# RWKV-7 chunk recursion on one core: tiles of one chunk's 64 columns, products in pairs of 64 rows

## The chip, the core and the metric

The kernel runs on one core of one Trainium2 chip. The metric is the time of one execution on the device in microseconds; three runs of the kernel before gave 2412.66, 2418.5 and 2420.95 us, median 2418.5. Five engines work at once, each on its own list of instructions in order, and semaphores tie them together: PE (the matrix engine, with a row of its own, PEld, for weight loads), DVE (vector), ACT (scalar), POOL and SP, which here only issues transfers.

## What is computed

A hybrid decoder of two layers takes one step for a prompt of 256 tokens and for eight sampled sequences of four tokens. The stage that the change touches is the recursion of the time mixing in layer 0, for 16 heads of 64 features:

```python
def step(S, inp):
    r_t, w_t, k_t, v_t, kk_t, a_t = inp
    sa = jnp.einsum('bhvk,bhk->bhv', S, -kk_t)
    S = S * w_t[:, :, None, :] + sa[..., None] * (kk_t * a_t)[:, :, None, :] + v_t[..., None] * k_t[:, :, None, :]
    return S, jnp.einsum('bhvk,bhk->bhv', S, r_t)

seq = tuple(jnp.swapaxes(t, 0, 1) for t in (r, decay, k, v, kk, a))
S_T, y = lax.scan(step, wkv0.astype(f32), seq)
```

Everything else (projections, output, dense and expert feed-forward, attention) is the same in both kernels.

## The kernel before

The program is a row of stages; each ends when all engines have finished it. `stage_wkv` is the one changed, beside a few lines of `stage_rwkv_in` in which POOL makes constant masks while PE does the input projections.

**The prompt.** The 256 tokens are four chunks of `CH = 64`. In a chunk the recursion becomes matrix products: products of the scaled keys with the scaled receptances (tile `M`, four 64 x 64 matrices for each head and chunk), the inverse of a triangular 64 x 64 matrix, and then maps from one chunk's state to the next. Two chunks are laid side by side, so that a tile has 128 rows and 128 columns in which only two 64 x 64 blocks on the diagonal are not zero; `G.mask4` and `G.level` mask the rest. A group m (0 to 3) is eight heads of one such pair of chunks. It is worked off in two halves (`st`) of four heads.

**The levels.** The inverse is deepened in five levels. In each, PE multiplies `M` with the inverse so far (`residue`, L658, into `u_bank`), DVE masks the result into `U` (`mask_residue`, L865), PE multiplies again twice (`deepen`, L668 and L672), and ACT copies the results to `T` and `tt` (L942, L947). Around it lie, for the next group, `fill` (L627, L628: the products) with `mask_products` (L853) and `start_inverse` (L860, L861) on DVE; `first_inverse` (L652, a transpose); `abar` and `z` (L634, L645), `inverse_times` (L684); and, for the group before, `read_state` (L695; DVE adds it at L871), `own_output` (L704, L705), `state_map` (L713) and `state_add` (L723, L724). All of these but the levels share two banks, `side0` and `side1`, which are handed out in the order of `side_uses`: the n-th user gets bank n modulo 2, and PE waits (`reserve`) until the user two places before has been read and freed.

**The samples.** Between the masks DVE advances the eight sampled sequences: 144 operations of 128 x 1024 elements (`sample`, L831 to L847), seven after each pair of residue masks, the last four after the last level. Their operands come by 24 small transfers that SP issues at the start of the stage (L1014). The chunk states follow in `state_step` (L738, L879 to L884) and `state_output` (L749, L898), one chunk inside group 2, the last two in the tail of the stage. The tail begins when DVE has done all sample operations and the last `read_state`.

The order on every engine is written out by hand. On DVE the core of it is:

```python
for m in range(4):
    for l in range(1, 6):
        for st in range(2):
            mask_residue(m, l, st)
        if m and l == 1:
            read_state(m - 1)
...
        for n in range(PER_LEVEL):
            sample(PER_LEVEL * (5 * m + l - 1) + n)
```

Of the kernel before, what the change touches and what calls it, by code (L numbers as in the profile page):

```python
# [6 lines left out]
ALU = mybir.AluOpType  # L7
# [194 lines left out]
def stage_rwkv_in(nc, G, R, io, idle):  # L202

    with Scope(nc, "rin") as s:
# [35 lines left out]
        with nc.Block() as block:  # L240
# [39 lines left out]

            @block.sync
# [266 lines left out]
def side_uses():  # L548
# [8 lines left out]
    for i in range(8):  # L557
        use(("fill", 0, i))
    use(("abar", 0), ("z", 0))
    for m in range(4):  # L560
        if m:
            use(("h1", m - 1), ("y2", m - 1), ("m1", m - 1, 0), ("m1", m - 1, 1), ("m2", m - 1, 0), ("m2", m - 1, 1))
        if m < 3:
            for i in range(6):
                use(("fill", m + 1, i))
        if m == 2:
            use(("s", 1, 0), ("s", 1, 1))
        if m < 3:
            use(("fill", m + 1, 6), ("fill", m + 1, 7))
# [5 lines left out]
    use(("h1", 3), ("y2", 3), ("m1", 3, 0), ("m1", 3, 1), ("m2", 3, 0), ("m2", 3, 1))  # L575
# [5 lines left out]
def stage_wkv(nc, G, R, W, io, outer):  # L581

    W.y, W.ys = outer.sb("y", [P, 2, D]), outer.sb("y_sample", [P, DS, HD])
    with Scope(nc, "wkv") as s:
# [15 lines left out]
        tile = lambda p: slice(P * p, P * p + P)  # L600
        state = lambda ch: M2[:, 0] if ch == 1 else Sab[:, ch % 2]
# [17 lines left out]
        with nc.Block() as block:  # L619
            @block.tensor  # L620
            def _(pe):
                def fill(m, i):
                    key, p, c, q = ("fill", m, i), m // 2, 4 * (m % 2) + i // 2, i % 2
                    reserve(pe, key)
                    f = slice(HD * q, HD * q + HD)
                    rhs = W.ar[f, c, :, tile(p)]
                    nc.tensor.matmul(side_of(key)[:, 0:256], W.kt[f, c, tile(p)], rhs, start=True, stop=True)  # L627
                    nc.tensor.matmul(side_of(key)[:, 256:512], W.bt[f, c, tile(p)], rhs, start=True, stop=True).then_inc(side_mm, 1)  # L628
# [9 lines left out]
                def z(m):  # L638
                    key = ("z", m)
                    reserve(pe, key)  # L640
                    emptied(pe, ("fill", m, 6))
                    emptied(pe, ("fill", m, 7))
                    for i in range(8):
                        h = 8 * (m % 2) + i
                        last = nc.tensor.matmul(side_of(key)[:, HD * i:HD * i + HD], M[:, m % 2, i, 0, :],  # L645
                                                W.vt[:, m // 2, HD * h:HD * h + HD], start=True, stop=True)
                    last.then_inc(side_mm, 1)

                def first_inverse(m, st):
                    pe.wait_ge(first, 2 * m + st + 1)  # L650
                    for h in range(4):
                        last = nc.tensor.transpose(t_bank[st][:, P * h:P * h + P], tt[:, m % 2, 4 * st + h, :], G.ident[:, :])  # L652
                    last.then_inc(t_mm, 1)

                def residue(m, l, st):
                    pe.wait_ge(t_ev, 10 * m + 2 * (l - 1) + st + 1)
                    for h in range(4):
                        last = nc.tensor.matmul(u_bank[st][:, P * h:P * h + P], M[:, m % 2, 4 * st + h, 2, :], T[:, st, h, :],  # L658
                                                start=True, stop=True)
                    last.then_inc(u_mm, 1)  # L660

                def deepen(m, l, st):
# [3 lines left out]
                    if l < 5:  # L666
                        for h in range(4):
                            last = nc.tensor.matmul(t_bank[st][:, P * h:P * h + P], tt[:, m % 2, 4 * st + h, :], U[:, st, h, :],  # L668
                                                    start=True, stop=True)
                        last.then_inc(t_mm, 1)  # L670
                    for h in range(4):
                        last = nc.tensor.matmul(tt_bank[st][:, P * h:P * h + P], U[:, st, h, :], tt[:, m % 2, 4 * st + h, :],  # L672
                                                start=True, stop=True)
                    last.then_inc(tt_mm, 1)

                def inverse_times(m, st):
# [6 lines left out]
                    for h in range(4):  # L683
                        last = nc.tensor.matmul(o[:, h // 2, :, h % 2, :], tt[:, m % 2, 4 * st + h, :], AZ[:, 4 * st + h],  # L684
                                                start=True, stop=True)
                    last.then_inc(side_mm, 1)

                def read_state(m):
                    key = ("h1", m)
# [2647 lines left out]
```

## Time and profile before

| | |
|---|---|
| median of three runs | 2418.5 us |
| profiled execution | 2427.26 us |
| its span, first to last instruction | 2425.5 us |
| PE busy | 2084.4 us (86%) |
| DVE busy | 1496.0 us (62%) |
| ACT busy | 1100.6 us (45%) |
| granted clock of PE, mean | 0.895 of 2.4 GHz |
| first fill of the stage on PE to its last state copy on ACT | 240.9 to 518.5 us |

All rows of the trace are of the profiled execution, so a sum over them is held against its 2427.26 us. Shares of the whole span mix stages with different limits; the stage is 278 us of it and is read by stretches of its own. "PEclk" is the share of the full clock that PE was granted. An fp32 product appears as two instructions on PE.

### The profile page before, as it was taken

How to read it: one execution, taken by the hardware profiler on the slowest of the kernel's cores; microseconds unless marked ns; L12 is line 12 of the kernel's file. 1: busy time of each engine (PE TensorE's matmuls, PEld its weight loads, DVE VectorE, ACT ScalarE, POOL GpSimd, SP SyncE). 2: the span in 40 equal slices, each digit the busy share in tenths (PEclk: the TensorE clock that was granted, in tenths of full speed). 3: DMA queues.
4: the chain of work that ended last, by engine and by line, in shares of the span. 5: the costliest groups of instructions: out<-in, count | busy, mean ns of one | idle time of the engine just before them, and what ended most of it. 6: DMA issues, size and time to landing. Idle time of an engine off the chain costs nothing. (4 is left out here: it accounts for less than half of the span.)

```text
span 2425.5 us, 30046 instructions
## 1 busy us (share of the span) xinstructions
PE 2084.4 (86%) x11680; PEld 1686.3 (70%) x11681; DVE 1496.0 (62%) x2086; ACT 1100.6 (45%) x1672; POOL 75.2 (3%) x110
## 2 busy tenths in 40 slices
PE   6976798756999788998975688669999999999997
PEld 4754788755999665555764466558888888888886
DVE  4125899863443205775126555258888888988985
ACT  3113132212343115775125344046777777777773
POOL 4000000000000000000010000000000000000000
PEclk8996789858999898998856798869999999999999
DMA  5100100022544536541011178369999999999992
GB/s 199 70 0 5 44 1 1 1 111 83 168 166 157 184 146 203 208 148 23 16 77 63 56 318 253 105 215 332 361 357 358 366 354 365 355 359 367 352 356 84
DMA packets 291220, 448.00 MB, mean 185 GB/s; under 512 B 41880, under 2 KB 254088, under 8 KB 288626
## 3 DMA queue, kind: packets, MB, share of 16 engines
q1 hardware_dynamic: 287324, 374.61, 45.9%
q0 software_dynamic: 3456, 71.30, 7.2%
q8 instruction: 95, 1.56, 0.3%
q14 instruction: 51, 0.42, 0.1%
q10 hardware_dynamic: 294, 0.11, 0.0%
HBM read 438.53 MB, written 14.85 MB: 187 GB/s over the span
## 5 line engine op out<-in xcount | busy, mean ns | idle before, releaser
L2866 DVE TENSOR_TENSOR moe.w_gate_up_lo<-mw.raw,moe.w_gate_up_hi 128x2048 fp32r<-128x2048 f32 x176 | 402.9, 2290 | 87.7 <-ACT moe.w_gate_up_hi L2809 86.6
L2809 ACT CAST moe.w_gate_up_hi<-mw.raw 128x2048 fp32r<-128x2048 f32 x176 | 337.8, 1920 | 115.6 <-PE moe.b L1120 111.2
L1118 PE MATMUL moe.b<-moe.w_gate_up_hi,moe.x_block_hi 128*128 128x512 f32 x704 | 284.0, 403 | 1.4 <-DVE moe.x_block_lo L2866 1.4
L1120 PE MATMUL moe.b<-moe.w_gate_up_hi,moe.x_block_lo 128*128 128x512 f32 x704 | 276.2, 392 | 0.0
L1119 PE MATMUL moe.b<-moe.w_gate_up_lo,moe.x_block_hi 128*128 128x512 f32 x704 | 275.5, 391 | 0.0
L2866 DVE TENSOR_TENSOR moe.w_down_lo<-mw.raw,moe.w_down_hi 128x2048 fp32r<-128x2048 f32 x88 | 201.3, 2288 | 14.3 <-ACT moe.w_down_hi L2815 14.3
L2815 ACT CAST moe.w_down_hi<-mw.raw 128x2048 fp32r<-128x2048 f32 x88 | 168.3, 1913 | 47.0 <-PE moe.b L1120 45.6
L1542 DVE COPY cmp.rows_t<-cmp.b 64x256 f32<-64x256 f32 (+1 forms) x288 | 114.1, 396 | 69.6 <-PE cmp.b L1507 66.2
L1118 PEld LDWEIGHTS moe.b<-moe.w_gate_up_hi,moe.x_block_hi 128*128 128x128 f32 x704 | 133.2, 189 | 29.7 <-DVE moe.x_block_lo L2866 1.8
L1120 PEld LDWEIGHTS moe.b<-moe.w_gate_up_hi,moe.x_block_lo 128*128 128x128 f32 x704 | 132.9, 189 | 28.5
L1119 PEld LDWEIGHTS moe.b<-moe.w_gate_up_lo,moe.x_block_hi 128*128 128x128 f32 x704 | 133.1, 189 | 27.9
L1118 PE MATMUL moe.b<-moe.w_down_hi,moe.hidden_t_hi 128*128 128x512 f32 x352 | 145.9, 414 | 1.7 <-DVE moe.hidden_t_lo L2866 1.7
L1530 PE MATMUL cmp.b<-cmp.rows_t,cw.w 128*128 128x512 f32 (+1 forms) x288 | 141.3, 578 | 0.3 <-issue 0.3
L1120 PE MATMUL moe.b<-moe.w_down_hi,moe.hidden_t_lo 128*128 128x512 f32 x352 | 138.4, 393 | 0.0
L1119 PE MATMUL moe.b<-moe.w_down_lo,moe.hidden_t_hi 128*128 128x512 f32 x352 | 137.4, 390 | 0.0
L1542 ACT COPY cmp.rows_t<-cmp.b 64x256 f32<-64x256 f32 (+1 forms) x288 | 99.7, 346 | 59.8 <-PE cmp.b L1507 56.9
L1118 PE MATMUL ffn.b<-ffn.xn_hi,ffn.w_hi 128*128 128x288 f32 x352 | 104.9, 298 | 16.6 <-DVE ffn.w_lo L1233 16.6
L1233 DVE TENSOR_TENSOR ffn.w_lo<-ffn.w,ffn.w_hi 128x4096 fp32r<-128x4096 f32 (+1 forms) x17 | 73.0, 4300 | 67.0 <-ACT ffn.w_hi L1207 67.0
L1119 PE MATMUL ffn.b<-ffn.xn_lo,ffn.w_hi 128*128 128x288 f32 x352 | 104.4, 297 | 0.0
L1120 PE MATMUL ffn.b<-ffn.xn_hi,ffn.w_lo 128*128 128x288 f32 x352 | 104.1, 296 | 0.0
L362 PE MATMUL rin.b<-rin.xm,rin.w_rkv 128*128 128x288 f32 x384 | 93.4, 406 | 0.0
L362 PEld LDWEIGHTS rin.b<-rin.xm,rin.w_rkv 128*128 128x128 f32 x384 | 72.9, 190 | 20.4 <-issue 0.4
(583 smaller groups left out, 3943.3 us busy)
## 6 DMA issues: line engine op xcount, KB each, us to landing
mw.raw<-in_moe_w_gate SPq DMA_DIRECT2D x176, 512.0 KB, 5.9
mw.raw<-in_moe_w_up SPq DMA_DIRECT2D x176, 512.0 KB, 7.9
mw.raw<-in_moe_w_down SPq DMA_DIRECT2D x176, 512.0 KB, 6.8
rin.w_rkv<-in_rw_w_rkv SPq DMA_DIRECT2D x3, 4096.0 KB, 17.2
ffn.w<-in_ffn_w_gate SPq DMA_DIRECT2D x11, 1024.0 KB, 5.2
ffn.w<-in_ffn_w_up SPq DMA_DIRECT2D x11, 1024.0 KB, 7.6
ffn.w<-in_ffn_w_down SPq DMA_DIRECT2D x10, 1024.0 KB, 6.9
out_win_kv_sample<-in_state_win_kv SPq DMA_DIRECT2D x1, 8128.0 KB
```

Source lines behind the costliest of these rows:

```text
L362: last = nc.tensor.matmul(b[:, 0:NT], big[:, (n - 3) % 2, k, P * c:P * c + P], xm[:, n % 2, k, :], start=(k == 0), stop=(k == DC - 1))
L1118: nc.tensor.matmul(out, w_hi, x_hi, start=start, stop=False)
L1119: nc.tensor.matmul(out, w_hi, x_lo, start=False, stop=False)
L1120: return nc.tensor.matmul(out, w_lo, x_hi, start=False, stop=stop)
L1233: nc.vector.tensor_tensor(WL[:, n % 2, 0:size(n)], w, WH[:, n % 2, 0:size(n)], ALU.subtract).then_inc(ready, 1)
L1530: last = nc.tensor.matmul(o, w1[:, x, i].rearrange("p j h -> p (j h)"), XT[:, x, i, :, 0:m], start=(i == 0), stop=(i == PAIRS - 1))
L1542: last = copy(packed[HD * h:HD * h + HD, q], turned_rows[HD * q:HD * q + HD, h])
L2809: nc.scalar.copy(wgu_hi[:, h % 3], raw_gu(t, x)).then_inc(gu_high, 1)
L2815: nc.scalar.copy(wd_hi[:, t % 2], raw_d(t)).then_inc(d_high, 1)
L2866: return nc.vector.tensor_tensor(out, x, high, ALU.subtract)
```

## The change

`tt`, `T`, `U` and `M` hold 64 columns in place of 128: rows 0 to 63 of a tile belong to the first chunk of the pair, rows 64 to 127 to the second, and the columns are those of the row's own chunk. The masks follow: at the end of `stage_rwkv_in` four copies on POOL put the lower diagonal block of `G.mask4` and `G.level` into columns 0 to 63, and `G.level[:, 6]` becomes the identity of each half. Each product of 128 rows becomes two products of 64 rows, one from rows 0 to 63 into partitions 0 to 63 and one from rows 64 to 127 into partitions 64 to 127 of the same bank. `first_inverse` becomes a product with the identity. A `fill` makes four heads (two of each q, each q with a bank of its own) in 16 products of 64 x 64 with 128 columns, where eight of 64 x 128 with 256 columns stood, and stands behind level 3 or 4. `read_state` takes both side banks, one for each chunk. Nothing is left out of the result.

```diff
+                first, second = slice(0, CH), slice(CH, P)
+                nc.gpsimd.tensor_copy(G.mask4[second, :, first], G.mask4[second, :, second])
+                nc.gpsimd.tensor_copy(G.level[second, 0:6, first], G.level[second, 0:6, second])
+                nc.gpsimd.tensor_copy(G.level[first, 6, first], G.ident[first, first])
+                nc.gpsimd.tensor_copy(G.level[second, 6, first], G.ident[second, second])
...
-            use(("h1", m - 1), ("y2", m - 1), ("m1", m - 1, 0), ("m1", m - 1, 1), ("m2", m - 1, 0), ("m2", m - 1, 1))
+            use(("h1", m - 1, 0), ("h1", m - 1, 1), ("y2", m - 1), ("m1", m - 1, 0), ("m1", m - 1, 1), ("m2", m - 1, 0), ("m2", m - 1, 1))
...
-        tt, T, U = s.sb("inv_t", [P, 2, 8, P]), s.sb("inv", [P, 2, 4, P]), s.sb("u", [P, 2, 4, P])
+        tt, T, U = s.sb("inv_t", [P, 2, 8, CH]), s.sb("inv", [P, 2, 4, CH]), s.sb("u", [P, 2, 4, CH])
...
-        M, Ss = s.sb("products", [P, 2, 8, 4, P]), s.sb("state_sample", [P, HD, HD])
+        M, Ss = s.sb("products", [P, 2, 8, 4, CH]), s.sb("state_sample", [P, HD, HD], side="right")
...
+        chunks = tuple(slice(CH * j, CH * j + CH) for j in range(2))
...
+                def fill(m, y):
+                    for q in range(2):
+                        reserve(pe, ("fill", m, y, q))
+                    for n, src in enumerate((W.kt, W.bt)):
+                        for cc in range(2):
+                            for q in range(2):
+                                for j in range(2):
+                                    f, c = slice(HD * q, HD * q + HD), 4 * (m % 2) + 2 * y + cc
+                                    ts = slice(P * (m // 2) + CH * j, P * (m // 2) + CH * j + CH)
+                                    at = 256 * cc + P * n
+                                    o = side_of(("fill", m, y, q))[chunks[j], at:at + P].rearrange("s (a t) -> s a t", a=2)
+                                    last = nc.tensor.matmul(o, src[f, c, ts], W.ar[f, c, :, ts], start=True, stop=True)
...
                 def residue(m, l, st):
                     pe.wait_ge(t_ev, 10 * m + 2 * (l - 1) + st + 1)
                     for h in range(4):
-                        last = nc.tensor.matmul(u_bank[st][:, P * h:P * h + P], M[:, m % 2, 4 * st + h, 2, :], T[:, st, h, :],
-                                                start=True, stop=True)
+                        for r in chunks:
+                            last = nc.tensor.matmul(u_bank[st][r, CH * h:CH * h + CH], M[r, m % 2, 4 * st + h, 2, :],
+                                                    T[r, st, h, :], start=True, stop=True)
                     last.then_inc(u_mm, 1)
...
                 def own_output(m):
...
+                        for r in chunks:
+                            nc.tensor.matmul(side_of(key)[r, HD * i:HD * i + HD], M[r, m % 2, i, 3, :],
+                                             Gt[r, i // 2, 1, i % 2, :], start=True, stop=False)
+                        for r in chunks:
+                            last = nc.tensor.matmul(side_of(key)[r, HD * i:HD * i + HD], M[r, m % 2, i, 1, :],
+                                                    W.vt[r, m // 2, HD * h:HD * h + HD], start=False, stop=True)
...
-                        if m < 3 and l == 3:
-                            fill(m + 1, 0)
-                            fill(m + 1, 1)
-                        if m < 3 and l == 4:
-                            fill(m + 1, 4)
-                            fill(m + 1, 5)
+                        if m < 3 and l in (3, 4):
+                            fill(m + 1, l - 3)
...
+                def mask_products(m, y):
+                    for q in range(2):
+                        key = ("fill", m, y, q)
+                        filled(dve, key)
+                        free(op(M[:, m % 2, 4 * y + q:4 * y + 4:2], side_of(key)[:, :].rearrange("p (i a t) -> p i a t", i=2, a=4),
+                                G.mask4[:, :, 0:CH].unsqueeze(1).to_broadcast([P, 2, 4, CH]), ALU.mult), key)
...
                 def read_state(m):
-                    key = ("h1", m)
-                    filled(dve, key)
-                    r = W.ar[:, 4 * (m % 2):4 * (m % 2) + 4, 1, tile(m // 2)]
-                    free(op(r, r, side_of(key)[:, :].rearrange("p (c t) -> p c t", c=4), ALU.add), key)
+                    for j in range(2):
+                        key, lo = ("h1", m, j), P * (m // 2) + CH * j
+                        filled(dve, key)
+                        r = W.ar[:, 4 * (m % 2):4 * (m % 2) + 4, 1, lo:lo + CH]
+                        free(op(r, r, side_of(key)[:, 0:4 * CH].rearrange("p (c t) -> p c t", c=4), ALU.add), key)
```

`z`, `deepen`, `inverse_times` and PE's `read_state` are split in the same way as `residue`; the copies on ACT take 256 columns in place of 512.

**DVE, group 0 from level 4 to level 5.** L853 and L871 mask the products of the next group, L865 and L883 the residue, L860/L861 and L878/L879 start an inverse, the others are sample operations. Before:

```order
L833 TENSOR_REDUCE wkv.sa_sample<-wkv.outer 128x16 [waits wkv.sample_ops]
L853 TENSOR_TENSOR wkv.products<-wkv.side,masks.mask_products 128x512 [waits wkv.side_products] x2
L865 TENSOR_TENSOR wkv.u<-wkv.u,masks.level 128x512 [waits wkv.u_products] x2
L853 TENSOR_TENSOR wkv.products<-wkv.side,masks.mask_products 128x512 [waits wkv.side_products] x2
L860 TENSOR_TENSOR wkv.products<-wkv.products,g.ident 128x4x128 [waits wkv.side_free1,wkv.side_free0]
L861 TENSOR_TENSOR wkv.inv_t<-wkv.products,masks.level 128x512 [waits wkv.dve_step]
```

With the change:

```order
L850 TENSOR_REDUCE wkv.sa_sample<-wkv.outer 128x16 [waits wkv.sample_ops]
L871 TENSOR_TENSOR wkv.products<-wkv.side,masks.mask_products 128x2x256 [waits wkv.side_products] x2
L883 TENSOR_TENSOR wkv.u<-wkv.u,masks.level 128x256 [waits wkv.u_products] x2
L878 TENSOR_TENSOR wkv.products<-wkv.products,masks.level 128x4x64 [waits wkv.side_free1,wkv.side_free0]
L879 TENSOR_TENSOR wkv.inv_t<-wkv.products,masks.level 128x256 [waits wkv.dve_step]
```

Two product masks ahead of the residue masks now do what four did, and the inverse starts right behind the residue masks, which are half as long.

**PE, the end of group 3.** The state read (L695, L717), the own output (L704 and L705, L727 and L730) and the first state map (L713, L739), with the side bank that each writes. Before:

```order
L695 MATMUL wkv.side0<-wkv.products,wkv.g 64x128 [waits wkv.side_free1,wkv.side_free0]
L695 MATMUL wkv.side0<-wkv.products,wkv.g 64x128 x7
L704 MATMUL wkv.side1<-wkv.g,wkv.products 128x64 [waits wkv.side_free1]
L705 MATMUL wkv.side1<-rw.vt,wkv.products 128x64
...
L713 MATMUL wkv.side0<-rw.bht,wkv.g 128x128 [waits wkv.side_free0]
L713 MATMUL wkv.side0<-rw.bht,wkv.g 128x128 x3
```

With the change:

```order
L717 MATMUL wkv.side1<-wkv.products,wkv.g 64x64 [waits wkv.side_free1,wkv.side_free0]
L717 MATMUL wkv.side1<-wkv.products,wkv.g 64x64
L717 MATMUL wkv.side0<-wkv.products,wkv.g 64x64 x2
...
L727 MATMUL wkv.side1<-wkv.g,wkv.products 64x64 [waits wkv.side_free1]
L727 MATMUL wkv.side1<-wkv.g,wkv.products 64x64
L730 MATMUL wkv.side1<-rw.vt,wkv.products 64x64 x2
...
L739 MATMUL wkv.side0<-rw.bht,wkv.g 128x128 [waits wkv.side_free0]
L739 MATMUL wkv.side0<-rw.bht,wkv.g 128x128 x3
```

The own output wrote the bank that the state read had not used; now it writes a bank that holds half of the state read.

## Rows read from the trace of the kernel before

**Rows 1.** Windows: stretch in us, its length, busy us (instructions) of each engine, granted clock.

```profile
261.00:314.70 53.70, 42.63 (x277) 38.94 (x276) 52.47 (x55) 13.11 (x23) 0.00 (x0) 0.81 0.00 1
314.70:370.00 55.30, 49.53 (x399) 45.86 (x398) 54.10 (x59) 17.31 (x33) 0.00 (x0) 0.94 0.00 1
370.00:441.30 71.30, 56.65 (x462) 52.40 (x460) 58.33 (x66) 17.50 (x33) 0.00 (x0) 0.86 0.00 1
493.50:517.50 24.00, 23.88 (x184) 22.51 (x184) 8.16 (x12) 3.00 (x9) 0.00 (x0) 0.50 0.01 2
...
423.30:425.10 1.80, 1.80 (x33) 1.76 (x32) 1.77 (x3) 0.59 (x1) 0.00 (x0) 1.00 0.00 0
```

**Rows 2.** Timeline: start, us, engine; SP's transfers of the samples, DVE's first sample.

```profile
241.28 18.41 SPq L1014 DMA_DIRECT2D rw.sv<-der.work  x24
...
261.06 2.36 DVE L831 TENSOR_TENSOR wkv.outer<-wkv.state_sample,rw.sv 128x1024 f32<-128x1024 f32 x2 [1.49 <-DMA rw.sv<-der.work]
```

**Rows 3.** Groups by line, DVE: busy us, mean ns of one, idle before and releaser.

```profile
L865 DVE TENSOR_TENSOR wkv.u<-wkv.u,masks.level 128x512 f32<-128x512 f32 x40 | 26.1, 682 | 16.8 <-PE wkv.u L658 16.7
```

**Rows 4.** Timeline, DVE: masks and sample operations back to back.

```profile
300.76 1.28 DVE L853 TENSOR_TENSOR wkv.products<-wkv.side,masks.mask_products 128x512 f32<-128x512 f32 x2
301.96 1.27 DVE L865 TENSOR_TENSOR wkv.u<-wkv.u,masks.level 128x512 f32<-128x512 f32 x2
...
308.61 2.35 DVE L843 TENSOR_TENSOR wkv.state_sample<-wkv.state_sample,wkv.outer 128x1024 f32<-128x1024 f32 x2
310.88 2.35 DVE L845 TENSOR_TENSOR wkv.outer<-wkv.state_sample,rw.sv 128x1024 f32<-128x1024 f32 x2
```

**Rows 5.** Timeline, DVE in the stage before: operations of 256 elements.

```profile
225.03 0.41 DVE L472 TENSOR_TENSOR der.work<-rw.kt,rw.wc 128x256 f32<-128x256 f32 x1
225.37 0.41 DVE L471 TENSOR_TENSOR der.work<-rw.bt,rw.wc 128x256 f32<-128x256 f32 x1
```

**Rows 6.** Timeline, DVE around the state step of group 2.

```profile
414.46 0.68 DVE L884 TENSOR_TENSOR wkv.state<-wkv.state_decayed,wkv.side 64x512 f32<-64x512 f32 x1 [0.21 <-PE wkv.side L738]
...
421.44 0.69 DVE L853 TENSOR_TENSOR wkv.products<-wkv.side,masks.mask_products 128x512 f32<-128x512 f32 x1 [1.31 <-PE wkv.side L628]
```

**Rows 7.** Timeline, PE and DVE at the end of group 2.

```profile
432.97 2.07 PE L684 MATMUL wkv.side<-wkv.a_and_z,wkv.inv_t 128*128 128x128 f32 x8 [7.17 <-DVE rw.y L898]
...
441.27 0.69 DVE L865 TENSOR_TENSOR wkv.u<-wkv.u,masks.level 128x512 f32<-128x512 f32 x1 [7.75 <-PE wkv.u L658]
```

**Rows 8.** Timeline, PE: full width, then the column halves of the state read.

```profile
313.56 2.00 PE L658 MATMUL wkv.u<-wkv.inv,wkv.products 128*128 128x128 f32 x16
315.49 1.09 PE L695 MATMUL wkv.side<-wkv.products,wkv.g 128*64 128x128 f32 x16
316.52 0.43 PE L704 MATMUL wkv.side<-wkv.g,wkv.products 128*128 128x64 f32 x2
```

**Rows 9.** Timeline, PE: products of 64 x 64, one quarter at a time.

```profile
423.32 1.90 PE L749 MATMUL wkv.side<-wkv.m,rw.ar 64*64 64x64 f32 x32
```

**Rows 10.** Timeline, PE: fills of two heads, two row halves, two banks.

```profile
404.77 0.71 PE L627 MATMUL wkv.side<-rw.ar,rw.kt 64*128 64x256 f32 x4
405.30 0.60 PE L628 MATMUL wkv.side<-rw.ar,rw.bt 64*128 64x256 f32 x4
```

**Rows 11.** Timeline, ACT and PE where the tail begins.

```profile
490.72 0.59 ACT L951 COPY rw.y<-wkv.side 128x512 f32<-128x512 f32 x1 [4.99 <-PE wkv.side L705]
493.52 3.09 PE L713 MATMUL wkv.side<-rw.bht,wkv.g 64*128 64x128 f32 x16 [2.84 <-DVE rw.ar L871]
496.43 0.79 PE L723 MATMUL wkv.side<-wkv.g,rw.bht 64*128 64x128 f32 x2
...
502.87 3.30 PE L738 MATMUL wkv.side<-wkv.state,wkv.m 64*64 64x64 f32 x32
```

**Rows 12.** The page's span in 40 slices of 60.6 us, busy tenths: PE and POOL.

```profile
PE   6976798756999788998975688669999999999997
...
POOL 4000000000000000000010000000000000000000
```

More of the change, by code:

```diff
@@ L555, in use @@
             uses[name] = len(uses)
-    for i in range(8):
-        use(("fill", 0, i))
+    for y in range(2):
+        use(("fill", 0, y, 0), ("fill", 0, y, 1))
     use(("abar", 0), ("z", 0))
@@ L621, in _ @@
             def _(pe):
[L622 to L628, printed above, removed]
+                def fill(m, y):
[10 more added lines that the diff above has]
+                                    last = nc.tensor.matmul(o, src[f, c, ts], W.ar[f, c, :, ts], start=True, stop=True)
+                                if n == 1 and cc == 1:
+                                    last.then_inc(side_mm, 1)
                 def abar(m):
@@ L651, in first_inverse @@
                     for h in range(4):
[L652 removed]
+                        for r in chunks:
+                            last = nc.tensor.matmul(t_bank[st][r, CH * h:CH * h + CH], tt[r, m % 2, 4 * st + h, :],
+                                                    G.level[r, 6, 0:CH], start=True, stop=True)
                     last.then_inc(t_mm, 1)
@@ L746, in state_output @@
                         for m in (2 * (ch // 2), 2 * (ch // 2) + 1):
-                            emptied(pe, ("h1", m))
+                            for j in range(2):
+                                emptied(pe, ("h1", m, j))
                         for c in range(DC):
@@ L751, in state_output @@
                         last.then_inc(side_mm, 1)
-                for i in range(8):
-                    fill(0, i)
+                for y in range(2):
+                    fill(0, y)
                 abar(0)
@@ L856, in start_inverse @@
                 def start_inverse(m, st):
                     at = M[:, m % 2, 4 * st:4 * st + 4, 2, :]
-                    emptied(dve, ("fill", m, 4 * st + 2))
-                    emptied(dve, ("fill", m, 4 * st + 3))
-                    step(op(at, at, four(G.ident[:, :]), ALU.add))
-                    op(tt[:, m % 2, 4 * st:4 * st + 4, :], at, four(G.level[:, 0, :]), ALU.mult).then_inc(first, 1)
+                    for q in range(2):
+                        emptied(dve, ("fill", m, st, q))
@@ L863, in mask_residue @@
+                    step(op(at, at, four(G.level[:, 6, 0:CH]), ALU.add))
+                    op(tt[:, m % 2, 4 * st:4 * st + 4, :], at, four(G.level[:, 0, 0:CH]), ALU.mult).then_inc(first, 1)
                 def mask_residue(m, l, st):
                     dve.wait_ge(u_mm, 10 * m + 2 * (l - 1) + st + 1)
-                    op(U[:, st], u_bank[st][:, :].rearrange("p (h t) -> p h t", h=4), four(G.level[:, l, :]), ALU.mult).then_inc(um, 1)
+                    op(U[:, st], u_bank[st][:, 0:4 * CH].rearrange("p (h t) -> p h t", h=4), four(G.level[:, l, 0:CH]),
+                       ALU.mult).then_inc(um, 1)
```

97 lines of the change are left out of this document (40 added, 57 removed).

## The prediction

> **What bounds it now.** The change touches one stage of the program, the chunk recursion of the time mixing, so I read first where that stage lies and which engine is full in it. The windows view [rows 1] has a stretch for each of the groups 0 to 2 and one for the tail (493.5 to 517.5); group 3 lies between them. DVE is busy 52.5 of 53.7, 54.1 of 55.3 and 58.3 of 71.3 us, PE 43 to 57. So DVE sets the pace of the groups, with a gap in the third. In the tail PE is busy 23.9 of 24.0 us and DVE 8.2: there PE sets the end. In the head, before 261 us, neither does: the first sample operation starts at 261.06, and what it waited for is the transfer of the sample rows, which the SP queue issues in 24 pieces over 18.4 us [rows 2].
>
> The sample operations on DVE don't change. The masking of the recursion does: 40 masks of the residue, 32 of the products, 8 and 8 operations that start an inverse, all of 512 elements a partition and 0.68 to 0.69 us each (the costliest line is in [rows 3], the others' 0.68 to 0.69 in [rows 4, 6]). Instructions of one engine overlap a little, so what counts on a full DVE is the step from start to start: two masks start at 300.76, the next pair at 301.96, so 0.60 us each; two sample operations start 2.27 us before the next two, 1.135 each [rows 4]. A 256-element operation of the stage before has a step of 0.335 us (225.03 to 225.37) [rows 5].
>
> **The change on DVE.** Half of each 128-column tile was another chunk's and always zero; it is gone.
> - Residue masks: 40 stay, with 256 elements in place of 512. Two lie in the head, where the transfer of [rows 2] hides them. 38 x (0.60 - 0.335) = 10.1 us.
> - Product masks: 32 become 16 of 512 elements, now written with a stride; I leave them at 0.60. Eight of the 32 lie in the head, so 12 of 24 go: 7.2 us.
> - Starting an inverse: 12 operations outside the head x 0.265 = 3.2 us.
> - Adding the read state: one 512-element operation per group becomes two of 256, three groups on the path: 3 x (0.67 - 0.60) = 0.2 us lost.
>
> Sum: 20.3 us less DVE work where DVE is the bound. The bounds: 0, if PE becomes the pace (a rival below), and 20.3 itself.
>
> **In the third stretch** DVE is idle 13 us. Around the state step it has five waits, from 0.21 us for the state products to 1.31 for two fills that stand behind the residue products on PE [rows 6]: from 414.25, where the first begins, to 421.44, where the last ends, stand four operations of 0.69 us, so 4.4 us are waits. The fills have moved ahead of this place, and the residue products get shorter. I keep 1.7 of it, so 2.6 us are won (between 0 and 3.6, for the state products stay). The long wait ahead of the next group, which ends at 441.27, hangs on a PE sequence that starts at 432.97 when DVE frees a bank: the two products of the inverse with 128 moving columns, two transposes, Z, the first residue [rows 7]. The ones with 128 columns need as many columns as before; only Z and the residue shrink. Between 0 and 2 us; I take 0.5.
>
> **The change on PE** has to be priced because a faster DVE needs it. At the full clock, 8 fp32 products of 128 rows and 128 columns (16 instructions, two for each) take until the next starts 1.93 us, 0.24 each [rows 8]. In their place stand 16 products of 64 x 64 with 64 columns. In one quarter of the array 32 such instructions took 1.90 us at the full clock [rows 9] and 3.30 in the tail at half of it [rows 11], 0.058 and 0.103 each. If the two quarters of a pair work at once, a pair of products (four instructions) costs 2 x 0.058 = 0.12 us; one behind the other, 4 x 0.058 = 0.23. No row of before shows two quarters on a diagonal writing one bank. The nearest are the two column halves of the state read, which write one bank from the same rows: 8 products of 128 columns between 315.49 and 316.52, 0.13 each, against 0.24 for full width [rows 8]: they do run abreast. And the fills of two heads, from different rows into different banks, start together: four fp32 products with 256 columns in 1.13 us, 0.28 each against the 0.48 that twice the 128-column price would be [rows 10]. I take 0.12 a pair, nearest to the column halves. Per level PE then has 24 pairs, 2.9 us, beside a DVE level of 2 x 0.335 + 7 x 1.135 = 8.6 us, so PE follows.
>
> The Trainium skill speaks against it: its page "TensorEngine Tiling (Array Packing)", section "Gotcha 1: PSUM Pressure", says that different row tiles cannot access the same PSUM bank at the same time, and the pairs here do that. No run here shows it yet; by it the sum would be that of the serial rival below.
>
> **The price on PE's clock.** A lighter PE is granted less clock. The groups show 0.81 to 0.94, and 0.50 in the tail, where PE was busy all the time but with 64-row products alone [rows 1]. Its two levels, 2.4 and 1.2 GHz, stand there as 1.00 (423.3 to 425.1) and 0.50 (the tail). At half clock a pair is 0.21 us. Level 3 of a group then holds 24 pairs (5.0), 16 state products of 64 rows with 128 columns at 0.40 (6.4; from 496.43 to 502.87 there are 16 [rows 11]) and a fill of 16 products, two abreast (3.4): 14.8 against 8.6 us. Level 1 holds the work of 48 pairs and a short wait, 10.9 against 9.3, and the way from level 5 to the next group some 12 against 8.7. All of it at half clock would cost 2 x 6.2 + 2.8 (the last group has no fill) + 3 x 1.6 + 2 x 3.3 = 27 us, at the full clock nothing. A group that falls behind keeps PE busy with pairs on both row halves, as the full-width products of before did. I take 3 us.
>
> **A new wait in the tail.** The state read now fills both side banks, so the group's own output, which used the other bank, must wait until DVE has added the first half. For the last group DVE does that only behind all sample operations. Before, the own output ended under them: ACT copied it at 490.72, and PE, idle for 2.84 us until DVE had added the state read, began the state map at 493.52 [rows 11]. Now 16 products of each kind, 16 pairs, stand ahead of the state map: 1.9 us at the full clock, 3.4 at half. Behind them 8 + 16 products of the maps cost 0.40 at half clock; if the pairs bring the clock up, these save up to 24 x 0.2 = 4.8 us. Ends: +3.4 and 1.9 - 4.8 = -2.9. I take +2, since the tail of before stayed at half clock to its end. The Trainium skill's page "TensorE: Matmul & The Clock Gate", Part 1, has the clock follow how busy PE is; the tail's rows, busy and at half clock, disagree, and by the page alone this term would be -2.9 and the sum 5 us better.
>
> **At nothing:** four copies on POOL behind its other masks. POOL works in the first slice of the span and then not before the 21st, and PE goes on with the projections of that stage through the next two [rows 12]; without that cover some 2 us. The ACT copies of half size: ACT waits for PE throughout.
>
> **Sum:** -20.3 - 2.6 - 0.5 + 3 + 2 = -18.4, so 18 us. The profiled execution took 2427.3 us (its span 2425.5) and would take 2409. It stands 8.8 above the median 2418.5 of the runs; what follows is sequential, so I carry the 18 us over: **2400.5 us**. Its own range takes the terms' ends together where they can meet: 2393 to 2411.
>
> **Rivals.**
> 1. *PE falls back to half clock and takes the pace.* For it: the tail of before, and PE at 42.6 of 53.7 us with a clock of 0.81 already in group 0. Against it: 0.94 in group 1, where PE has most to do. Wholly at half clock the cost is 27 + 3.4 against 23 won, so 2426; half of it gives 2414. Chance 0.19: no change 0.13, slower 0.06.
> 2. *The quarters of a pair don't run at once.* Each pair then costs 0.23 us, as much as the full-width product, and the own output and the products of the inverse up to twice that of before. With 64 rows at a time the clock is that of the tail: 576 pairs x 4 x 0.103 = 237 us, the 32 pairs with 128 columns 27, the maps, fills and state steps some 80: about 345 us in place of 277. It decides where a level's PE work passes DVE's 8.6 us: 24 x 0.41 = 9.9 alone is over. Slower: some 2487. For it nothing in the rows; against it the column halves. Chance 0.08.
> 3. *No wait is added and the clock holds* (tail -2.9, new idle 0): 2392. It lies in the forecast's side, chance 0.15 of the whole.
>
> My forecast and rival 3 share the remaining 0.73, of which about 0.01 is within 0.3%. 0.3%, 7 us, is about what a measurement of this kernel can tell from no change. Range 2390 to 2420: below it lies a tenth, above it the serial rival and the worst of rival 1. Faster 0.72, no change 0.14, slower 0.14.
>
> **What would show it.** In the profile after: residue masks of 0.40 to 0.43 us and 16 product masks of some 0.68; residue products (a group of 16 pairs) within 1.1 us at full clock, starts of a pair's instructions a few ns apart; the first sample operation still at 261; PE idle ahead of the own output of group 3, ended by DVE's state read; the stage some 18 us shorter, ahead of an unchanged rest. It is wrong if the pairs' starts are evenly 58 ns or more apart, if DVE idles before residue masks for more than 5 us in groups 1 and 2, or if the product masks with their stride cost 1 us.

## The result and the profile after

The changed kernel takes 2385.7 us (median of 4 runs, 2382.9 to 2387.7) against 2415.6 for the kernel before (four runs; the forecast started from 2418.5, the median of three of them): ratio 0.9875, 95% interval 0.9857 to 0.9893, so 26 to 35 us faster. A second set of runs gave 0.9878 (0.9857 to 0.9898). Forecast were 18 us and 2400.5; the direction was right, the size too small, and the time lies below the range.

The profiled execution took 2387.7 us (span 2385.9). Between the two profiles lie 39.6 us: 0.7 ahead of the stage, 6.1 behind it in work that did not change, and 32.7 in the stage; the medians moved by 29.9. To see where, I cut the stage at the first sample operation and at the four DVE additions of a state read. Windows view of the kernel before (stretch, length, busy us of PE, PEld, DVE, ACT, POOL, granted clock), groups 0 to 3 and the tail:

```profile
261.00:316.60 55.60, 44.53 (x300) 40.55 (x298) 53.85 (x57) 13.11 (x23) 0.00 (x0) 0.82 0.00 1
316.60:371.80 55.20, 49.43 (x397) 45.76 (x397) 54.08 (x58) 17.31 (x33) 0.00 (x0) 0.94 0.00 1
371.80:443.20 71.40, 56.74 (x461) 52.50 (x462) 58.32 (x64) 17.50 (x33) 0.00 (x0) 0.86 0.00 1
443.20:492.80 49.60, 40.94 (x352) 39.61 (x352) 49.60 (x49) 15.84 (x30) 0.00 (x0) 0.97 0.00 1
492.80:517.40 24.60, 23.88 (x184) 22.51 (x184) 8.83 (x14) 2.93 (x8) 0.00 (x0) 0.50 0.01 2
```

and of the changed kernel:

```profile
259.10:306.10 47.00, 25.70 (x548) 24.73 (x548) 46.87 (x53) 8.20 (x20) 0.00 (x0) 0.66 0.01 1
306.10:353.70 47.60, 33.80 (x756) 32.45 (x756) 47.53 (x56) 13.11 (x33) 0.00 (x0) 0.82 0.01 2
353.70:413.60 59.90, 39.87 (x820) 37.98 (x820) 52.00 (x62) 13.10 (x33) 0.00 (x0) 0.80 0.01 2
413.60:461.10 47.50, 27.60 (x594) 26.40 (x592) 47.47 (x49) 11.29 (x29) 0.00 (x0) 0.83 0.01 2
461.10:484.00 22.90, 21.07 (x248) 19.71 (x248) 8.93 (x15) 3.52 (x10) 0.00 (x0) 0.72 0.01 2
```

PE is busy 19 us less in group 0 and the clock it is granted is *lower* than before (0.66 to 0.83 against 0.82 to 0.97). Yet DVE, busy 46.9 of 47.0 us, waits for it less. The table splits the stage (DVE steps from start to start, summed over its timeline, and its idle time between them; the tail ends with the last state output on DVE).

| | before | after | measured | forecast |
|---|---|---|---|---|
| head, stage start to first sample | 20.2 | 18.9 | -1.2 | 0 |
| DVE's steps of the recursion, groups 0 to 3 | 14.1, 14.4, 18.6, 5.4 | 7.2, 7.9, 12.2, 3.3 | -21.9 | -20.3 |
| DVE idle, groups 0 and 1 | 1.7, 1.1 | 0.1, 0.1 | -2.6 | +3 (clock) |
| DVE idle, group 2 | 13.1 | 7.9 | -5.2 | -3.1 |
| tail | 23.5 | 21.7 | -1.8 | +2 |
| sum | | | -32.7 | -18.4 |

The sample operations stay at 39.7 us a group (44.2 in group 3, which has the last four). The DVE operations that answer to [rows 3, 4], groups by line:

```profile
L883 DVE TENSOR_TENSOR wkv.u<-wkv.u,masks.level 128x256 f32<-128x256 f32 x40 | 15.2, 415 | 10.9 <-PE wkv.u L675 10.7
L871 DVE TENSOR_TENSOR wkv.products<-wkv.side,masks.mask_products 128x512 f32<-128x512 f32 x16 | 10.2, 681 | 16.2 <-PE wkv.side L638 16.2
```

The residue masks cost 415 ns in place of 682, 0.33 from start to start; the strided product masks are as long as before, half as many.

A level of 48 products without other PE work, timeline of PE at the full clock; it answers to [rows 8, 9]:

```profile
431.29 0.68 PE L686 MATMUL wkv.t<-wkv.u,wkv.inv_t 64*64 64x64 f32 x16 [0.64 <-DVE wkv.u L883]
431.81 0.63 PE L691 MATMUL wkv.tt<-wkv.inv_t,wkv.u 64*64 64x64 f32 x16
432.27 0.63 PE L686 MATMUL wkv.t<-wkv.u,wkv.inv_t 64*64 64x64 f32 x16
432.74 0.63 PE L691 MATMUL wkv.tt<-wkv.inv_t,wkv.u 64*64 64x64 f32 x16
433.21 1.10 PE L675 MATMUL wkv.u<-wkv.inv,wkv.products 64*64 64x64 f32 x32
```

16 instructions start every 0.46 to 0.52 us, 0.03 each, where one quarter alone needed 0.059. Taken one by one, the instructions of the two quarters of a pair start some 6 ns apart and the next two some 52 ns later, so two take as long as one did in a single quarter: the two quarters of a pair are at work at once, into one bank. The 24 pairs take 2.8 us; I had 2.9. In group 2 (timeline, PE and DVE, to hold beside [rows 6, 7]):

```profile
394.18 0.69 DVE L904 TENSOR_TENSOR wkv.state<-wkv.state_decayed,wkv.side 64x512 f32<-64x512 f32 x1 [0.59 <-PE wkv.side L764]
395.04 0.42 DVE L883 TENSOR_TENSOR wkv.u<-wkv.u,masks.level 128x256 f32<-128x256 f32 x1 [0.17 <-PE wkv.u L675]
...
405.82 1.97 PE L704 MATMUL wkv.side<-wkv.a_and_z,wkv.inv_t 64*64 64x128 f32 x16 [6.58 <-DVE rw.y L918]
...
412.70 0.89 DVE L883 TENSOR_TENSOR wkv.u<-wkv.u,masks.level 128x256 f32<-128x256 f32 x2 [6.33 <-PE wkv.u L675]
```

The waits around the state step are down from 4.4 to 1.4 us, the long one from 7.75 to 6.33. In the head, the first sample operation still waits for the transfers, 7.6 us now in place of 1.5 [rows 2]; their issue took 17.2 us in place of 18.4 (timeline, SP and DVE):

```profile
240.60 17.20 SPq L1024 DMA_DIRECT2D rw.sv<-der.work  x24
...
259.16 2.36 DVE L848 TENSOR_TENSOR wkv.outer<-wkv.state_sample,rw.sv 128x1024 f32<-128x1024 f32 x2 [7.62 <-DMA rw.sv<-der.work]
```

The head's shorter recursion is therefore worth nothing yet. Last, the clock. Group 1 by levels, then the tail by its parts (own output; maps and additions; first state step and output; second), windows view:

```profile
305.40:314.00 8.60, 6.93 (x204) 6.53 (x195) 8.60 (x12) 3.33 (x9) 0.00 (x0) 1.00 0.01 2
314.00:322.60 8.60, 7.42 (x126) 7.36 (x127) 8.60 (x10) 2.33 (x7) 0.00 (x0) 0.80 0.01 2
322.60:332.20 9.60, 4.30 (x132) 3.97 (x130) 9.60 (x11) 2.22 (x6) 0.00 (x0) 0.99 0.01 2
332.20:342.80 10.60, 6.29 (x128) 6.16 (x128) 10.56 (x14) 1.49 (x4) 0.00 (x0) 0.66 0.01 2
342.80:353.00 10.20, 8.76 (x176) 8.34 (x180) 10.17 (x13) 3.74 (x8) 0.00 (x0) 0.70 0.02 4
...
461.60:465.10 3.50, 3.50 (x64) 3.49 (x64) 0.27 (x1) 0.00 (x0) 0.00 (x0) 0.50 0.02 5
465.10:470.60 5.50, 5.43 (x53) 5.05 (x49) 0.00 (x0) 2.78 (x7) 0.00 (x0) 1.00 0.00 0
470.60:475.80 5.20, 3.98 (x65) 3.85 (x64) 3.43 (x5) 0.73 (x2) 0.00 (x0) 0.95 0.00 0
475.80:482.10 6.30, 6.30 (x67) 6.14 (x67) 4.03 (x6) 0.00 (x0) 0.00 (x0) 0.50 0.02 4
```

The full clock stands mostly in levels 1 to 3, which carry the state read, the own output, the maps and the additions as well as their pairs; the half clock in levels 4 and 5, behind 5.9 and 4.3 us in which PE waited for a mask. DVE is busy throughout either. In the tail the forecast wait is there (timeline, PE: the own output):

```profile
461.60 0.48 PE L727 MATMUL wkv.side<-wkv.g,wkv.products 64*64 64x64 f32 x4 [7.40 <-DVE rw.ar L891]
```

The own output costs 3.5 us at half clock, and behind it the clock comes up and the maps and additions take 5.5 us where they took 9.3 [rows 11].

### The profile page after: what moved, and what is told of

It is laid out like the page before. It is cut to its first block and busy times, and to the rows that moved or that the text cites. A ratio compares the mean times of both kernels' runs of the same rounds, so it can differ in the third digit from the quotient of the medians.

```text
span 2385.9 us, 32938 instructions
## 1 busy us (share of the span) xinstructions
PE 2009.3 (84%) x13120; PEld 1623.5 (68%) x13121; DVE 1470.6 (62%) x2074; ACT 1083.0 (45%) x1672; POOL 76.0 (3%) x114
## 5 line engine op out<-in xcount | busy, mean ns | idle before, releaser
L368 PEld LDWEIGHTS rin.b<-rin.xm,rin.w_rkv 128*128 128x128 f32 x384 | 73.0, 190 | 20.3 <-issue 0.4
```

What stands on the lines that cost most here:

```text
L368: last = nc.tensor.matmul(b[:, 0:NT], big[:, (n - 3) % 2, k, P * c:P * c + P], xm[:, n % 2, k, :], start=(k == 0), stop=(k == DC - 1))
```

## Experiments

Each was timed against the kernel before on the same chip; in brackets the 95% interval of the ratio. The changed kernel stands at 0.9875 and 0.9878. A difference in us is one of medians of different sets, in which the changed kernel alone moved by 3.2 us; where that is too coarse, the length of the stage in the profiles decides.

**DVE as wide as before.** The residue masks write 512 elements again.

```diff
-op(U[:, st], u_bank[st][:, 0:4*CH] as (4, CH), level, mult)
+op(UU[:, st], the same broadcast to (2, 4, CH), level, mult)      # U = UU[:, :, 0]
```

> The changed kernel with residue masks of 512 elements again (the 256 written twice, side by side), all else as it is; PE's products stay pairs. Theory A (DVE is the pace of every group and each mask counts with its step): 38 x 0.27 = 10.2 us more, total 2396, steps of 0.60 us in the trace and no new wait. Theory B (part of the gain of the narrower masks is hidden behind PE): under 6 us more.

2394.9 us, 0.9911 (0.9893 to 0.9929): 9.2 more; first sample to last output 233.4 us in place of 223.7. No new wait. Theory A: with pairs on PE, each DVE step counts in full.

**DVE's part alone, on the kernel before.**

```diff
-op(U[:, st], u_bank[st], level, mult)
+n = P if m == 0 and l == 1 else CH
+op(U[:, st, :, 0:n], u_bank[st][:, :, 0:n], level[:, 0:n], mult)  # products, inverse: n = CH from m = 2
```

> The kernel before, with DVE's part of the change alone: residue masks from the second level on, and the product masks and inverse starts of groups 2 and 3, are done on 256 elements (columns 0 to 63 of each tile); the other half of the columns is not masked, which leaves out that part of the computation. PE keeps its products of 128 rows and 128 columns. DVE work falls by 38 x 0.265 + 16 x 0.265 + 8 x 0.265 = 16.4 us. Theory A (the gain needs both: with full-width products PE is already as late as DVE in group 1, where it is busy 50.5 of 56.3 us at a clock of 0.94): only part comes, 5 to 11 us under the kernel before, and DVE's idle time ahead of residue masks grows in groups 1 and 2. Theory B (DVE alone sets the pace): 16 us under the kernel before, some 2400.

2405.5 us, 0.9951 (0.9934 to 0.9968): 12.2 under the kernel before, between the two theories. DVE's steps fell by 16.0 us, and its idle time rose by 3.3 (group 1 from 1.1 to 2.5, group 2 from 13.1 to 14.8). So full-width PE follows a faster DVE most of the way, at a clock of 0.97 in group 1 (windows):

```profile
314.60:365.70 51.10, 47.88 (x397) 44.63 (x398) 48.60 (x59) 17.30 (x33) 0.00 (x0) 0.97 0.00 1
```

What the rest of the change adds, the lighter PE and the fills that moved, is a turn of sign: waits that grew by 3.3 us here shrank by 7.8 in the changed kernel.

**Quarter by quarter.** Same products, other order.

```diff
-for h in range(4):
-    for r in chunks:
+for r in chunks:
+    for h in range(4):
```

> The pairs of the residue, the two inverse products, the first inverse and the products of the inverse are issued quarter by quarter: four products of one quarter, then four of the other, so that no two stand abreast. In the changed kernel's profile a pair takes 0.115 us at the full clock; 24 pairs a level. Theory A (the pairs run abreast, and that is what keeps PE behind DVE): each level costs PE 24 x 0.115 = 2.8 us more at the full clock. PE's idle time in group 1 is 0.8, 2.1, 0.8, 5.9 and 4.3 us ahead of its five levels, so three levels of groups 1 to 3 run over by 2.0, 0.7 and 2.0: some 15 us more, about 2400, if the clock stays. Theory B (products of one quarter alone are granted half the clock, as the 64-row products in the tail of the kernel before): 24 x 0.41 = 9.9 us a level, over DVE's 8.6, and PE sets the pace everywhere: 60 to 110 us more, DVE idle ahead of every residue mask, granted clock 0.5 to 0.6. Theory C (the quarters write one bank and never ran at once): no change, 2386.

2390.6 us, 0.9900 (0.9873 to 0.9927); the stage is 5.3 us longer, between theories C and A, and the trace says why (timeline, PE):

```profile
323.93 0.79 PE L686 MATMUL wkv.t<-wkv.u,wkv.inv_t 64*64 64x64 f32 x13 [1.34 <-DVE wkv.u L883]
324.50 0.27 PE L691 MATMUL wkv.tt<-wkv.inv_t,wkv.u 64*64 64x64 f32 x1
324.55 0.22 PE L686 MATMUL wkv.t<-wkv.u,wkv.inv_t 64*64 64x64 f32 x1
324.61 0.26 PE L691 MATMUL wkv.tt<-wkv.inv_t,wkv.u 64*64 64x64 f32 x1
```

Products of the next group, which sit on the first quarter, start among those of the second. Taken one by one, the instructions of the first quarter, while they are alone, start 58 to 59 ns apart behind the first, and once the second quarter has begun many come in couples 3 to 7 ns apart. The edit did not take the concurrency away, so it doesn't price it; that the pairs run abreast rests on these starts and on those above.

**Every pair twice.** PE gets the work that half clock would mean, DVE none.

```diff
-for h in range(4):
+for h in (0, 1, 2, 3) * 2:        # residue, t, tt
```

> Every pair of the residue and of the two products of the inverse is issued twice in a row into the same place, so a level's 24 pairs cost PE 5.6 us at the full clock in place of 2.8 (a level without other work took 2.80 in the changed kernel), as much as the pairs alone would at half clock. DVE work is unchanged. Theory A (PE was hidden with room: 0.8, 2.1 and 0.8 us ahead of the three levels of a group that carry other PE work, 4 and more ahead of the two others, and the clock stays up where PE is full): these three run over by 2.0, 0.7 and 2.0 in groups 1 to 3, group 0 by nothing, some 15 us more, about 2400. Theory B (the prediction's price: all PE work at half the speed costs up to 27 us, the pairs' share of it most): 20 us and more, and DVE idle ahead of masks in every level, group 0 too. Theory C (a busier PE is granted more clock and takes all of it back): under 5 us.

2391.4 us, 0.9908 (0.9891 to 0.9924): 5.7 more; in the stage 227.2 us in place of 223.7, 3.5 more. Windows of its groups 0 to 3:

```profile
258.20:306.30 48.10, 32.42 (x900) 31.44 (x900) 47.29 (x54) 8.21 (x20) 0.00 (x0) 0.82 0.01 2
306.30:354.90 48.60, 43.74 (x1204) 42.53 (x1204) 47.87 (x56) 13.21 (x33) 0.00 (x0) 0.93 0.01 3
354.90:416.40 61.50, 48.10 (x1268) 46.41 (x1268) 52.02 (x62) 13.21 (x33) 0.00 (x0) 0.89 0.01 3
416.40:463.70 47.30, 37.41 (x1008) 36.41 (x1008) 47.30 (x49) 11.39 (x29) 0.00 (x0) 0.89 0.01 3
```

PE is busy 161.7 us in place of 127.0 and the groups are hardly longer: the clock went from 0.66, 0.82, 0.80 and 0.83 to 0.82, 0.93, 0.89 and 0.89. Nearest to theory C. This is the answer to my 3 us: with more work, PE loses idle time and is granted more clock. DVE's idle time in groups 0 to 2 is 11.0 us here, 8.1 in the changed kernel and 15.9 before. So with pairs as long as the full-width products some 3 us of waits are back; the other 5 went with the rest of the change, of which the moved fills were not tried alone.

**Maps ahead of the own output**, in the tail alone, PE and ACT in the same order.

```diff
-read_state(3); own_output(3); state_map(3, 0..1); state_add(3, 0..1)
+read_state(3); state_map(3, 0..1); state_add(3, 0..1); own_output(3)
```

> In the tail alone the own output of group 3 is moved behind its state maps and state additions, as much work as in the changed kernel in another order. Tail of the changed kernel: 22.9 us, 3.6 of them the own output at half clock, then the maps at 0.25 us a product at the full clock. Theory A (the clock came up because the pairs stood ahead of the maps): the maps and additions now run at half clock, 24 products x (0.40 - 0.25) = 3.6 us more, and the own output later gives at most 1.7 back: tail 24 to 27 us, total 2387 to 2390. Theory B (the clock comes up some time after PE has work again, whatever work it is): maps at half clock for the first 3.6 us and then at the full clock, the tail as long as now within 1 us, total 2385 to 2387.

2388.1 us, 0.9894 (0.9866 to 0.9922), not to be told from the changed kernel's two medians (2385.7 and 2388.9); the tail's own time tells: 23.8 us in place of 21.7, a little under theory A's 24 to 27. Its maps and additions, own output, and the two state steps with their outputs, windows:

```profile
461.20:470.50 9.30, 9.30 (x48) 9.00 (x48) 0.27 (x1) 2.20 (x6) 0.00 (x0) 0.50 0.01 2
470.50:474.00 3.50, 3.50 (x65) 3.47 (x65) 1.38 (x2) 0.73 (x2) 0.00 (x0) 0.50 0.00 0
474.00:478.30 4.30, 4.12 (x68) 3.85 (x66) 2.08 (x4) 0.58 (x1) 0.00 (x0) 0.90 0.00 0
478.30:483.80 5.50, 4.67 (x65) 4.42 (x66) 3.98 (x6) 0.00 (x0) 0.00 (x0) 0.80 0.02 4
```

Nine microseconds of 64-row products, PE busy all the time, at half clock; the clock comes up only behind the pairs, as theory A says, and then quickens the state steps.

**State read of group 3 ahead of the last four samples.**

```diff
-for n in range(20 * PER_LEVEL, SAMPLE_OPS): sample(n)
 read_state(3)
+for n in range(20 * PER_LEVEL, SAMPLE_OPS): sample(n)
```

> DVE adds the state read of group 3 ahead of its last four sample operations instead of behind them (PE has the read ready at 454.2 us, 2.4 us before those four begin). Theory A (the tail hangs on PE's sequence that starts with that addition): own output and maps start 4.5 us earlier, under the samples; DVE waits 9.8 us for the maps now, so nothing else is late: stage 4.5 us shorter, total 2381. Theory B (the clock takes it back: under the samples PE is at half clock, and the maps run at 0.40 us a product instead of 0.25): 1 us shorter at most, total 2385.

2379.3 us, 0.9852 (0.9829 to 0.9875); the stage 4.8 us shorter. Theory A.

**State output of group 2 behind two samples of its level.**

```diff
 sample(PER_LEVEL * (5 * m + l - 1) + n)
+if m == 2 and l == 5 and n == 1: state_output(1)
```

> The addition of the first chunk pair's state output (group 2, level 5) stands on DVE behind two of that level's seven sample operations instead of behind all seven. PE has its products ready at 398.7 us; DVE frees the bank at 405.8 now, and PE waits for that 6.6 us ahead of the products of the inverse, DVE 6.3 us ahead of the next residue masks. Theory A (that wait of DVE is the bank alone): five samples of 1.135 earlier, 5.7 us of the 6.3 go, total 2380. Theory B (another release is next, the inverse or the fills of group 3): 0 to 3 us.

2379.8 us, 0.9846 (0.9823 to 0.9868). DVE's wait ahead of group 3 is gone (timeline, DVE: the output at 399.34, then samples, then the mask, with no bracket):

```profile
399.34 1.30 DVE L918 TENSOR_TENSOR rw.y<-rw.y,wkv.side 64x512 f32<-64x512 f32 x2
...
406.46 0.76 DVE L883 TENSOR_TENSOR wkv.u<-wkv.u,masks.level 128x256 f32<-128x256 f32 x2
```

Idle time in group 2 falls from 7.9 to 1.6 us: the long wait hung on the release of the bank alone.

**Eight of the 24 sample-row transfers issued by ACT.**

```diff
-for i in range(6): ... sp.dma_start(W.sv[:, i, t], ...)
+for i in range(2, 6): ... sp.dma_start(...)        # i = 0, 1: act.dma_start, ahead of ACT's copies
```

> Eight of the 24 transfers of the sample rows are issued by ACT at the start of the stage, 16 stay on SP. DVE is idle 7.6 us ahead of its first sample operation in the changed kernel (1.5 before), so the shorter head of the change is hidden there. Theory A (the issue of 24 transfers on one queue, 17.2 us, is what the first sample waits for): 16 of them take 11.5 us, the first sample starts 5 to 6 us earlier, total 2380. Theory B (the transfers themselves are as slow, or ACT's copies of the inverse come later by the time of the issues and the residue with them): 0 to 2 us.

> The kernel with eight sample-row transfers on ACT once more, unchanged: its first sample came 5.0 us earlier after the stage's start, and its tail at half clock took 26.8 us against 21.7 in the changed kernel. Theory A (whether the clock comes up in the tail differs from execution to execution of one kernel): this profile may show either, with the clock up between the own output and the state steps and a tail of 21 to 23 us, and the times spread over some 8 us. Theory B (an earlier tail always misses it): a tail at half clock throughout, 26 to 27 us, again.

2383.3 us, 0.9859 (0.9836 to 0.9882), and 2382.2, 0.9846 (0.9827 to 0.9865). SP's issue falls to 12.2 us and the first sample starts 14.0 us behind the stage's start in place of 18.9: theory A for the head. But the stage gained only 0.6 us in the first profile, because the tail took 26.8 us in place of 21.7. Its own output and its maps, windows of the two profiles, and in the first the rest of PE's tail:

```profile
457.60:461.10 3.50, 3.50 (x64) 3.42 (x64) 0.20 (x1) 0.00 (x0) 0.00 (x0) 0.50 0.02 5
461.10:470.40 9.30, 9.30 (x50) 9.01 (x48) 0.00 (x0) 2.79 (x7) 0.00 (x0) 0.50 0.00 0
470.40:484.20 13.80, 13.80 (x135) 13.10 (x135) 8.16 (x12) 0.73 (x2) 0.00 (x0) 0.50 0.01 2
```

```profile
463.30:466.80 3.50, 3.50 (x64) 3.43 (x64) 0.21 (x1) 0.00 (x0) 0.00 (x0) 0.50 0.02 5
466.80:476.10 9.30, 9.30 (x52) 9.01 (x48) 0.00 (x0) 2.78 (x7) 0.00 (x0) 0.50 0.00 0
```

Here the clock does not come up behind the own output, in both (theory B of the repeat). So pairs ahead of the maps are not enough by themselves; what else it takes stays open. The medians lie 2.4 and, with both kernels on one chip, 6.7 us under the changed kernel's, more than the 0.6 us of the profiled stages, so the tail may have come out otherwise in executions without a profile; no run shows it. The repeat of the changed kernel:

> The changed kernel once more, unchanged, to see how firm its tail is. Theory A (the tail's clock differs from execution to execution): tail between 21 and 27 us, clock up at another place or not at all. Theory B (fixed by the order of the work): clock up 3 to 5 us behind the state read again, tail 21.7 within 0.5, groups 47.0, 47.6, 59.9 and 47.5 us within 0.5.

2388.9 us; groups of 47.0, 47.6, 59.9 and 47.5 us and a tail of 21.7, all as in the first profile, and the clock's steps at the same places of the work within 0.1 us. Theory B, as far as two profiles of each kernel go: the tail's clock is not left to chance from execution to execution; it goes with the work that comes before.

**The moves together, and two more.** `moves` holds the three last edits; `all` adds six samples a level in group 3, with nine behind the state read, and the state steps and outputs with their two row halves side by side:

```diff
-for q in range(2):
-    for c in range(DC): matmul(side_of(("s", ch, q))...)
+for c in range(DC):
+    for q in range(2): matmul(side_of(("s", ch, q))...)
```

> The changed kernel with three moves at once: state read of group 3 ahead of the last four samples, state output of group 2 behind two samples of its level, eight of the sample-row transfers issued by ACT. They lie in three places that follow each other. Theory A (they add up): 4.6 + 6.3 + 3.3 to 5.0 us of the stage, total 2371. Theory B (the tail's clock takes part back, as when the transfers were split: the tail took 26.8 us at half clock in that profile and 21.7 in the changed kernel's): 5 us less won, 2376.

> As the kernel with the three moves, and two more: the levels of group 3 hold six sample operations in place of seven, so that nine stand behind the state read, where DVE waits 9.8 us for the maps in the changed kernel; and the state steps and state outputs issue the two row halves of a product side by side in place of one half after the other (64-row products into two banks, in the changed kernel 0.107 us an instruction at half clock). Theory A: five samples of 1.135 go under the wait, 5.7 us; the four steps of the tail, 3.4 us each at half clock and 1.9 at the full one, shorten by 1 to 1.5 us each, 4 to 6 us: some 10 to 11 us under the kernel with the three moves, 2361. Theory B (group 3 is then paced by PE, with its levels of 7.5 us of DVE work): DVE idle ahead of the residue masks of group 3, only the tail's 4 to 6 us won.

2372.8 us, 0.9827 (0.9809 to 0.9846), and 2364.4 us, 0.9791 (0.9774 to 0.9807). In the stage the moves add up: it is 16.3 us shorter, as much as the 4.8, the 6.5 of the early output and the head's 5.0 together, and the tail keeps its 21.7 us. The median fell by 12.9, between the two theories. In `all` a state step of 32 instructions takes 1.15 us at the full clock and 1.97 at half, where it took 2.0 and 3.2 (timeline, PE):

```profile
451.70 1.15 PE L765 MATMUL wkv.side<-wkv.state,wkv.m 64*64 64x64 f32 x32 [0.88 <-issue]
...
457.76 1.97 PE L765 MATMUL wkv.side<-wkv.state,wkv.m 64*64 64x64 f32 x32 [1.48 <-DVE rw.y L922]
```

Group 3 falls from 43.0 to 37.3 us with DVE never idle, so PE does not pace it; the tail, with nine samples (10.2 us) on DVE in it, takes 23.4 us, 1.7 more than in `moves`. So the profiled stage is 3.2 us shorter than that of `moves` and the median 8.4 lower, short of the 10 to 11 of theory A; what the shorter state steps gave was not separated. `all` is 21 us under the changed kernel and the fastest here.

## Why the prediction was right in kind and too small

- **What bounds the stage** held. DVE paces the groups before and after, PE the tail. DVE's term was 20.3 us and measured 21.9; the steps of 0.33 and 0.60 us were right, but 19 of the 62 residue and product masks of before were followed by a wait and counted with 0.68 to 0.69 in place of 0.60.
- **The pairs** held: 24 in 2.8 us. The serial rival falls. The Trainium skill's page "TensorEngine Tiling (Array Packing)", section "Gotcha 1: PSUM Pressure", has different row tiles unable to access one bank at once; the trace shows no such turn-taking for quarters on a diagonal, whose instructions started some 6 ns apart into one bank.
- **"I take 3 us" for PE's clock is the step that failed most**, 5.6 us off. The clock did fall, as rival 1 said, to 0.66 in group 0. The price was wrong: I charged half clock to full levels, and it fell on those with idle time; the levels with most work had 0.80 to 1.00, and twice the pairs brought the clock up and cost 3.5 us. The ends I gave, 0 to 27, also left out a gain: the kernel before showed 2.8 us of DVE waits for PE in groups 0 and 1, and a PE that finishes earlier ends those too. They went, and with every pair twice 1.5 us of them are back.
- **"I take +2" for the tail** was the wrong end, 3.8 us off. The wait was where I said and its 3.5 us were right. But behind the pairs the clock came up for the maps, which I had only as the favourable end (-2.9); -1.8 was measured. The order test agrees: with the maps first they ran at half clock. The split transfers, where the clock stayed down behind the same pairs, leave the mechanism open in part. I argued from the tail of before, which had no pairs. The Trainium skill's page "TensorE: Matmul & The Clock Gate", Part 1, has the clock follow how busy PE is, which came closer for this kernel than my reading; in the tail of the split transfers, at half clock and busy to its end, the row disagrees with it.
- **Group 2** was 2.1 us too small: the state-step waits gave 3.1 us for my 2.6, the long wait 1.4 for 0.5, small waits the rest. (4.4 less 1.7 is 2.7, not 2.6, and half of rival 1 is 2410 by its own figures, not 2414; neither moves the forecast.) Of the state-step waits, the 1.31 us for the fills have no counterpart, since the fills stand earlier now; the two waits for the residue, 1.31 and 1.02 us before and 0.17 and 0.41 now, are 0.70 and 0.51 with every pair twice. The cause of the long wait, the bank that DVE frees late, is shown by the early output.
- **The head** was taken as fixed. It gave 1.2 us by a shorter issue of the same 24 transfers; why it is shorter was not tried.
- **The range** failed since these errors have one sign. Rival 3, with the clock and the tail favourable, stood at 2392; with the best ends of group 2 too the terms make 28.8 us and 2390, the lower edge, and 29.9 were measured, because none of the ends held the waits that vanish in groups 0 and 1 or a shorter head. Of the 14.8 us between 2400.5 and 2385.7, 2.9 are the median of the kernel before, which the fourth run lowered.

## What to carry to other kernels

When a full engine gets less work, list every wait it has on the engine that gets lighter too: those go with the work, and belong in the range as a gain. Price a lower clock only where the slowed engine has no idle time, level by level; a mean clock over a stretch said nothing of the cost here. Behind such a change, look at the in-order engine's queue for additions that stand behind unrelated work: two such moves gave 5.8 and 6.4 us here, against 29.9 for the whole change.

## What the runs showed of the hardware that was not expected

- The same tail took 21.7 or 26.8 us by the clock alone, and which it was repeated in two profiles of each kernel, though the stage of one kernel began at another time in the span (first sample at 255.9 and 261.6 us). In these profiles, work moved early in the stage so took back 5 us at its end; with two further moves beside it, it did not.
- PE, given 35 us more work in the groups, took most of it out of its idle time and a higher granted clock.
- PE starts products on a quarter that is free beside those still running on another, though the program lists them one quarter after the other; alternating them was worth 5.3 us of the stage here.
